# Matmul order inside a split-precision product: three passes over the chunks, or three matmuls for each chunk

## What was changed

`three_passes` builds the list of (term, chunk) pairs that it then emits. Term 0 is w_hi x_hi, term 1 is w_lo x_hi (`part == 1` takes the low weights), term 2 is w_hi x_lo. Where no `chunks` are given and `tail` is 0, the list now runs over the chunks on the outside and over the terms 0, 2, 1 on the inside. Openings and products with a tail keep their order. The waits are emitted where a matmul first needs them, so they move with the matmuls.

```diff
     def three_passes(p, u, out, sides, start, stop, event, chunks=None):
 
         n = p.kcs
         split = (range(n - p.tail), range(n - p.tail, n)) if chunks is None else (chunks,)
-        passes = [(part, k) for ks in split for part in range(3) for k in ks]
+        if chunks is None and not p.tail:
+            passes = [(part, k) for k in range(n) for part in (0, 2, 1)]
+        else:
+            passes = [(part, k) for ks in split for part in range(3) for k in ks]
         for at, (part, k) in enumerate(passes):
             stationary, moving, chunk = sides(k, int(part == 1), int(part == 2))
             yield from wait_weights(u, part == 1, 1 if chunks is None else 2 * k // n)
```

## The computation

```python
def first_block(x, ...):
    for i in range(DEPTH):
        h = rmsnorm(x, norm_mix[i])
        z = h @ w_in[i]                       # 1024 x 5400
        ...
        y_a = nsa_mixer(...) @ w_up_nsa[i]
        y_b = retention(rq, rk, rv, rg) @ w_up_ret[i]
        mix = jax.nn.sigmoid(merge_a) * y_a + jax.nn.sigmoid(merge_b) * y_b
        x = x + mix @ w_out[i]
        h = rmsnorm(x, norm_mlp[i])
        x = x + jnp.square(jax.nn.relu(h @ w_ff1[i])) @ w_ff2[i]
        gate = jax.nn.sigmoid(rmsnorm(x, norm_ple[i]) @ w_ple_gate[i])
        x = x + gate * (p[i] @ w_ple[i])
    return x

def second_block(x, meta_tokens, ...):
    for layer in range(DEPTH):
        proj = _rmsnorm(h_res, ln1_g[layer]) @ w_in[layer]
        ...                                   # three attentions: out_a, out_b, out_c
        merged = (gates[:, :, 0] * (out_a @ wb_a.T)
                  + gates[:, :, 1] * (out_b @ wb_b.T)
                  + gates[:, :, 2] * (out_c @ wb_c.T))
        h_res = h_res + merged @ w_out[layer]
        h2 = _rmsnorm(h_res, ln2_g[layer])
        h_res = h_res + jnp.square(jax.nn.relu(h2 @ w_ff1[layer])) @ w_ff2[layer]
    return h_res[:, PAD + N_META:]
```

## Baseline

| what | value |
|---|---|
| device time, median of 3 (lowest to highest) | 1943.36 us (1943.36 to 1945.66) |
| profiled execution: time / span | 1941.67 us / 1940.3 us |
| TensorE: matmuls busy, instructions | 1878.2 us (97%), 15266 |
| TensorE: weight loads busy, instructions | 1777.6 us (92%), 15266 |
| VectorE busy | 1216.3 us (63%) |
| ScalarE busy | 1028.8 us (53%) |
| granted TensorE clock | 0.995 of full speed |
| chain that ended last: PE in all / PE at L978 / DVE units_lo L1897 / ACT units_hi L1485 | 76% / 66% / 5% / 1% |

### Its profile

How to read it: one execution, slowest core, us unless ns; L and a number is a source line. 1 busy time by engine, 2 the same in 40 slices (tenths; PEclk the granted TensorE clock), 3 DMA queues, 4 the chain that set the end, 5 groups by cost and what they waited for, 6 DMA issues and landing times.

```text
span 1940.3 us, 35908 instructions
## 1 busy us (share of the span) xinstructions
PE 1878.2 (97%) x15266; PEld 1777.6 (92%) x15266; DVE 1216.3 (63%) x1937; ACT 1028.8 (53%) x1832; POOL 52.4 (3%) x53
## 2 busy tenths in 40 slices
PE   7998999999998999999999999999999999899999
PEld 7878999999878999999999789999999987799999
DVE  5566876557566876557666467765456664667643
ACT  5453666446543666446645656555446456556642
POOL 0010000000010000000000000000000000000000
PEclk9999999999999999999999999999999999999999
DMA  8323455556323455453332233444444321344543
GB/s 340 143 88 131 174 197 181 207 219 230 131 88 112 178 208 192 184 211 144 142 114 94 77 109 128 172 177 174 174 174 145 117 99 66 119 153 174 189 181 131
DMA packets 46095, 303.95 MB, mean 157 GB/s; under 512 B 6384, under 2 KB 9200, under 8 KB 9712
## 3 DMA queue, kind: packets, MB, share of 16 engines
q1 hardware_dynamic: 43568, 291.23, 41.1%
q10 hardware_dynamic: 2368, 10.43, 1.4%
HBM read 300.03 MB, written 1.05 MB: 155 GB/s over the span
## 4 chain that ended last, share of the span: by engine, by line
PE 76%; DVE 12%; ACT 6%; issue 4%; DMA 1%; ACTq 0%; SPq 0%; DVEq 0%
PE ps L978 66%; DVE units_lo L1897 5%; PE ps L1375 2%; ACT units_hi L1485 1%; ACT e L1641 1%; PE ps L1344 1%; DMA raw_units<-in_stream 1%; PE ps L1244 1%; PE ps L1250 1%; DVE small L2109 1%; PE ps L1291 1%; PE ps L1316 1%; DVE sums L1908 1%; ACT e L1792 0%; ACT gate L1864 0%
## 5 line engine op out<-in xcount | busy, mean ns | idle before, releaser
L1897 DVE TENSOR_TENSOR units_lo<-raw_units,units_hi 128x1024 fp32r<-128x1024 f32 (+2 forms) x548 | 662.1, 1221 | 112.7 <-ACT units_hi L1485 111.5
L1485 ACT ACTIVATE units_hi<-raw_units 128x1024 fp32r<-128x1024 f32 (+2 forms) x548 | 558.1, 1039 | 159.0 <-PE ps L978 147.0
L978 PE MATMUL ps<-h_hi,units_hi 128*128 128x256 f32 (+1 forms) x2512 | 393.3, 290 | 16.7 <-ACT units_hi L1485 11.1
L978 PE MATMUL ps<-h_hi,units_lo 128*128 128x256 f32 (+1 forms) x2512 | 379.5, 284 | 5.0 <-DVE units_lo L1897 4.7
L978 PE MATMUL ps<-h_lo,units_hi 128*128 128x256 f32 (+1 forms) x2512 | 375.7, 283 | 1.1 <-POOL h_lo L2402 1.1
L978 PEld LDWEIGHTS ps<-h_hi,units_hi 128*128 128x128 f32 x2512 | 335.5, 189 | 29.9 <-ACT units_hi L1485 11.1
L978 PEld LDWEIGHTS ps<-h_hi,units_lo 128*128 128x128 f32 x2512 | 334.1, 189 | 8.2 <-DVE units_lo L1897 7.7
L978 PEld LDWEIGHTS ps<-h_lo,units_hi 128*128 128x128 f32 x2512 | 332.2, 188 | 1.7 <-POOL h_lo L2402 1.5
L978 PE MATMUL ps<-ff_hi,units_hi 128*128 128x256 f32 (+1 forms) x1024 | 141.0, 280 | 0.0
L978 PE MATMUL ps<-ff_hi,units_lo 128*128 128x256 f32 (+1 forms) x1024 | 140.9, 280 | 0.0
L978 PE MATMUL ps<-ff_lo,units_hi 128*128 128x256 f32 (+1 forms) x1024 | 140.9, 280 | 0.0
(11 more groups left out here) (383 smaller groups left out, 2264.4 us busy)
## 6 DMA issues: line engine op xcount, KB each, us to landing
raw_units<-in_stream SPq DMA_DIRECT2D x274, 1024.0 KB, 4.8
w_k<-in_w ACTq DMA_DIRECT2D x4, 1024.0 KB, 7.1
w_v<-in_w ACTq DMA_DIRECT2D x4, 1024.0 KB, 9.7
consts<-in_consts SPq DMA_DIRECT2D x1, 1072.0 KB, 7.7
x_res<-in_x SPq DMA_DIRECT2D x2, 512.0 KB, 5.4
out_x<-x_res SPq DMA_DIRECT2D x8, 128.0 KB, 5.1
consts<-in_consts ACTq DMA_DIRECT2D x1, 928.0 KB, 7.8
merge<-merge ACTq DMA_DIRECT2D x8, 68.2 KB, 2.3
```

Source lines behind the costliest of these rows:

```text
L978: i = matmul(out, stationary, moving, start=start and at == 0, stop=stop and at == len(passes) - 1, skip_group_check=True)
L1485: i = activation(m.hi[:, slot, cols], m.raw[:, u % NRAW, cols], ACT.Copy)
L1897: i = tt(m.lo[:, slot, cols], m.raw[:, u % NRAW, cols], m.hi[:, slot, cols].bitcast(F32), ALU.subtract)
```

## Measured

Run time stayed within half a per cent, up by 0.46%.

The changed kernel takes 1952.62 us (median of 5, 1950.76 to 1955.80) against 1943.36 us: 1.0046 times the time before, 95% interval 1.0031 to 1.0061, so slower by about 9 us. The profiled execution took 1953.34 us with a span of 1952.0 us (1941.67 and 1940.3 before): 11.7 us more.

A forecast was written before the change was run, and what follows sets the result against it. The prediction took TensorE, busy for 97% of the span, to set the time. Pitch 0 and waits +3.5 + 1 - 1, less about 1 absorbed, gave +2.5 us: 1945.8 us, range 1938 to 1952.

The forecast's parts named there:

- No load falls away, and no matmul: On TensorE, all 15266 weight loads and all matmuls were expected to stay, although w_hi of a chunk is used twice running.
- Pitch term: 0: In the reordered products, changing the moving tile at every matmul was claimed to leave the time per matmul unchanged: 0 us.
- 0.7 us for each late w_lo: Where VectorE's split is already late, w_lo is wanted six matmuls sooner: up to 0.7 us each, 3.5 us at most.
- 0.8 us twice: The wait for h_lo from GpSimd was to grow by some 0.8 us at two places, within a +1 us term.
- about 1 was counted as absorbed: Of the added waits for low halves, about 1 us was expected to be absorbed by the next wait.
- 1 us of relief at the last chunks of a late activation: The last chunks of a late activation are wanted later in the new order, claimed to save about 1 us.
- the MLP stretches stay free of waits: In the MLPs, splits run two units ahead, so nothing was expected to move there.
- The strongest rival: Array 3 ns cheaper per matmul when its stationary tile repeats, some 8,000 matmuls, minus 24 us; faster by over 0.2%: 0.13.

## Afterwards

### Why the prediction was wrong

The forecast was 1945.8 us, 2.5 us slower. The measured outcome, 9.3 us slower (1.0046, 1.0031 to 1.0061), has one main cause and two smaller ones. The main cause is that a matmul over activation tiles with rows of 272 elements starts later after its predecessor when the product goes chunk by chunk: with the new order in the MLP products alone, which have no waits, the kernel took 1948.28 us against 1942.86 us, 5.4 us more (about 1.3 of it by a mean clock of 0.9934 in place of 0.9941), and its four wait-free stretches grew by the same 0.80, 0.80, 0.94 and 1.44 us as in the changed kernel. The second is the earlier need of the low halves: with the old order and only the new order's waits the kernel took 1946.51 us. The third is a lower mean clock, in part within both of these. In the profiled pair, which lies 11.7 us apart, the three are about 5.2, 3.0 and 3.6 us.

- **No load falls away, and no matmul.** Right: 15266 and 15266 in both kernels.
- **"Pitch term: 0"** (the pitch, here called the step, is the time from one matmul's start to the next). This is the step that failed. The forecast took a product over two chunks that changes its source after every second matmul and still starts one each 113 ns, and carried it over to all products. That product reads a tile with rows of 256 elements (1024 bytes), and the second MLP product of the first two layers, whose tile `ff` has such rows too, keeps 113.3 ns in either order. The bulk of the reordered matmuls reads rows of 272 elements. In ff1, the first MLP product, of the first two layers they lost 2.4 ns each (0.80 us over 336), in the third layer, the first of the second kind, the stretch of 1536 lost 0.94 us. In all the trace gives 5.2 us for the term, 4.0 us of it in the MLPs. How the rows lie matters by itself: with those of the high half of `ff` set 264 elements apart, the new order cost 2.5 us in a stretch of 1464 matmuls and not 0.8. No run moved the rows of `h`, and the spacing isn't all: another tile with rows of 256 elements, `mix`, stood at 118 ns before. That before, 8 matmuls over `ff` took 0.91 us and 8 over `h` (rows of 272) 0.93 to 0.94 us in neighbouring rows of one trace, was the sign to look for: a step that differs between two tiles at the same number of columns may not be carried from one to the other.
- **0.7 us for each late w_lo, ten places of which five count, +2.5 us net.** The mechanism was right. The wait for w_lo grew by 4.3 us (4.9 to 9.2) and that for `h_lo` by 1.8 us (1.1 to 2.9), against 3.5 us and, for `h_lo`, 0.8 us twice, of which the sum took 1; 1.4 us came back at the wait on `rk`, where about 1 was counted as absorbed. The 1 us of relief at the last chunks of a late activation isn't seen: PE waited 1.1 us for `h_hi` before and after. That the MLP stretches stay free of waits was right. The forecast of the net was a little low: 3.0 us in the trace, and 3.7 us for the kernel with the waits alone, clock included.
- **The strongest rival, an array that is cheaper when its stationary tile repeats (1919 us).** No such gain. With the terms ordered so that the moving tile repeats instead, the kernel took 1953.29 us against 1952.62 us, and its four MLP stretches are as long as with the change.
- **The clock wasn't in the sum.** The mean granted clock was 0.9941 before (19 executions; a twentieth, of 1955.09 us at 0.943, is left out) and 0.9922 after (5); 0.0019 x 1952 us makes an estimate of 3.7 us at most. Of the 9.3 us between the medians the other two terms leave only about 1, since the profiled execution of the kernel before was 1.7 us faster than its median; the clock's share is known no better than that. In the profiled pair, PE got through 21 matmuls in place of 36 between 104 and 108 us. That the clock falls for a while in the attention stages is seen in both kernels. The mean was lower with a pure change of waits (0.9933), with the new order inside the MLPs alone (0.9934) and, in one execution, with the old order and no earlier wait but one tile's rows set apart (0.993). What brings the extra falls was not isolated.

The Trainium skill ("TensorE: Matmul & The Clock Gate", section "Back-to-back issue gap") gives N/2.4 + 2.5 ns as the gap of an isolated matmul of N columns at the full clock, and says that a stream of weight loads and matmuls departs from it, above it at small N and below it at large N. For 256 columns the formula makes an estimate of 109 ns; it has no term for the order or for how the rows lie. Measured here, with a weight load for each matmul, were 113.3 ns on `ff` with rows of 256 elements and 117 to 120 ns on `h`, so the trace is above it and the measurement decides.

### What to carry to other kernels

Before a reordering is costed at nothing, compare the start-to-start step of the same matmul shape over different tiles in the trace: where it differs (113 against 117 ns here), something besides the shape sets it, and the order of operands may move it too, here by 0.7 to 2% (0.94 us over the 1104 reordered matmuls of the third layer's MLP, 0.80 us over 336 in the first). On a kernel that is 97% TensorE, a nanosecond a matmul is 10 us over 10,000 matmuls. A term put at nothing needs a row for each kind of tile, not for one. An order that wants the late half of an operand after two matmuls instead of eight pays that difference at each place where the producer is already late. Here the mean clock was lower too, for which the runs show no cause.

### What the runs showed of the hardware

- Setting the rows of one moving tile 264 elements apart instead of 256, with nothing else changed in the computation (the tiles behind it move by 1 KB), made each of two stretches of 1464 matmuls 2.6 us longer (168.72 to 171.30 us); its matmuls went from a step of 113 to one of 118 to 119 ns, while those on the tile beside it kept 113.
- The same matmuls can have two steps. The first products after the attention (`mix`) keep their order and their rows of 256 elements in both kernels, and yet the stretch of 70 went from 8.53 us, in the kernel before,

```profile
222.62 8.53 PE ps L978 x70
```

to 8.24 us in the changed one,

```profile
225.49 8.24 PE ps L983 x70
```

  that is from 118 to 113.3 ns by the rows of its timeline. The second layer shows the same pair. The order of the products is not what sets it: with the old order and only the earlier waits, the first layer's stretch took 8.53 us and the second's 8.23 us, and with the old order and the rows of `ff_hi` set apart both took 8.24 us. Each kernel was traced once, so whether the step belongs to the kernel or changes from execution to execution is open. `mix` gave back 1.5 us within the 5.2 us above.
